# A second mixer in another order, with GpSimd adding up the squares of its norms

**Profiler page.** One profiled execution on the slowest core, in us unless ns is written; L12 is line 12 of the kernel. 1 busy time (PEld: TensorE's weight loads), 2 busy tenths in 40 slices (PEclk: granted clock), 3 DMA queues, 4 the chain that ended last, 5 costly groups with the idle time before them and its releaser, 6 DMA issues. The chain is left out here.

```text
span 1220.9 us, 22708 instructions
## 1 busy us (share of the span) xinstructions
PE 1155.2 (95%) x8522; PEld 1054.0 (86%) x8522; DVE 813.0 (67%) x1638; ACT 591.9 (48%) x1088; POOL 92.1 (8%) x92
## 2 busy tenths in 40 slices
PE   5999999998998999999999989999999979989998
PEld 5998999988997998988899978788787769888788
DVE  4747767669886865656665754566767657675785
ACT  4746454562232443434343544555565546555563
POOL 1302210003231000000000000000000000001000
PEclk9999999999998999999999999999999989889999
DMA  7563544443323553488886771222212215322210
GB/s 272 205 192 123 174 158 154 157 138 122 121 87 105 185 173 100 142 307 308 286 284 212 270 279 52 70 70 70 70 53 70 69 53 165 113 87 87 69 53 36
DMA packets 48060, 175.02 MB, mean 143 GB/s; under 512 B 5392, under 2 KB 5520, under 8 KB 47568
## 3 DMA queue, kind: packets, MB, share of 16 engines
q1 hardware_dynamic: 47088, 168.92, 41.1%
q0 software_dynamic: 864, 4.65, 1.1%
HBM read 172.50 MB, written 1.05 MB: 142 GB/s over the span
## 5 line engine op out<-in xcount | busy, mean ns | idle before, releaser
L1993 DVE TENSOR_TENSOR w_lo<-w_raw,w_hi 128x1024 fp32r<-128x1024 f32 (+1 forms) x272 | 329.7, 1220 | 176.6 <-ACT w_hi L1729 151.5
L1729 ACT CAST w_hi<-w_raw 128x1024 fp32r<-128x1024 f32 (+1 forms) x272 | 274.9, 1036 | 82.7 <-PE lin L1370 55.9
L1368 PE MATMUL lin<-XH,w_hi 128*128 128x256 f32 x448 | 129.1, 288 | 15.4 <-DVE w_lo L1993 15.4
L1369 PE MATMUL lin<-XL,w_hi 128*128 128x256 f32 x448 | 127.5, 285 | 0.0
L1370 PE MATMUL lin<-XH,w_lo 128*128 128x256 f32 x448 | 127.4, 284 | 0.0
L1368 PE MATMUL lin<-NH,w_hi 128*128 128x256 f32 x416 | 120.3, 289 | 0.0
L1369 PE MATMUL lin<-NL,w_hi 128*128 128x256 f32 x416 | 117.6, 283 | 0.0
L1370 PE MATMUL lin<-NH,w_lo 128*128 128x256 f32 x416 | 117.6, 283 | 0.0
L1368 PEld LDWEIGHTS lin<-XH,w_hi 128*128 128x128 f32 x448 | 86.7, 194 | 17.3 <-ACT w_hi L1729 13.9
L1885 ACT ACTIVATE probs<-score,stat 128x512 f32<-128x512 f32 (+1 forms) x88 | 53.0, 607 | 92.1 <-DVE stat L2319 68.9
L1368 PEld LDWEIGHTS lin<-NH,w_hi 128*128 128x128 f32 x416 | 79.6, 191 | 12.6 <-issue 12.6
(11 more groups left out here) (406 smaller groups left out, 3149.0 us busy)
## 6 DMA issues: line engine op xcount, KB each, us to landing
w_raw<-in_ada SPq DMA_DIRECT2D x48, 512.0 KB, 4.9
w_raw<-in_w_out SPq DMA_DIRECT2D x32, 512.0 KB, 3.3
w_raw<-in_gate SPq DMA_DIRECT2D x22, 512.0 KB, 5.9
w_raw<-in_up SPq DMA_DIRECT2D x22, 512.0 KB, 3.8
w_raw<-in_ffn_out SPq DMA_DIRECT2D x16, 512.0 KB, 4.1
w_raw<-in_q SPq DMA_DIRECT2D x16, 512.0 KB, 4.2
w_raw<-in_z SPq DMA_DIRECT2D x16, 512.0 KB, 3.3
w_raw<-in_k SPq DMA_DIRECT2D x10, 512.0 KB, 3.4
```

Source lines behind the costliest of these rows:

```text
L1368: nc.tensor.matmul(bank[:, 0:W], wh, moving(H, kk), start=first, stop=False)
L1369: nc.tensor.matmul(bank[:, 0:W], wh, moving(L, kk), start=False, stop=False)
L1729: scal.copy(w_hi[:, i % HL, 0:n], raw[:, tile["i"] % RAW, 0:n]).then_inc(w_hi_ready, 1)
L1993: vec.tensor_sub(w_lo[:, i % HL, 0:n], raw[:, tile["i"] % RAW, 0:n], w_hi[:, i % HL, 0:n].bitcast(F32)).then_inc(w_lo_ready, 1)
```

**Timings so far.**

| | before |
|---|---|
| time, median of 3 runs (lowest, highest) | 1222.55 us (1221.6, 1223.28) |
| profiled execution: its time, its span | 1222.68 us, 1220.9 us |
| TensorE products, busy | 1155.2 us (95%) |
| VectorE, busy | 813.0 us (67%) |
| ScalarE, busy | 591.9 us (48%) |
| GpSimd, busy | 92.1 us (8%) |
| TensorE clock granted, mean | 0.981 of full speed |
| VectorE, busy tenths from 977 us, slices of 30.5 us | 6 7 6 5 7 6 7 5 7 8 5 |

**Reference program.**

```python
def rms_norm(x, g):                       # also without g, per head
    return x * rsqrt(mean(x * x, -1) + 1e-6) * g

for i in range(2):                        # x: 256 tokens, xc: 256 context tokens
    shift, scale, gate = adaln(c, ada_w[i], ada_b[i])          # and the same of c_ctx
    h  = rms_norm(x,  pre_g[i]) * (1 + scale)  + shift
    hc = rms_norm(xc, pre_g[i]) * (1 + cscale) + cshift
    # i == 0, 8 heads: q, k, v, z = h @ a_w_in; rotary q, k; keys are tokens and context
    #   o = softmax(q1 k1) v - lam * softmax(q2 k2) v
    #   y = (rms_norm(o, subln_g) * (1 - lam_init) * silu(z)) @ w_out[0], for x and xc
    # i == 1, 8 query heads on 2 key heads: q, k normed per head, rotary
    #   y = (softmax(q k) v * silu(z)) @ w_out[1], for x alone
    x = x + gate * rms_norm(y, post_g[i])
    if i == 0:
        xc = xc + cgate * rms_norm(yc, post_g[i])
```

**Change tried.** The attention's first scores come ahead of the second query tile and of the residual's last norm. The gate's silu is computed as 0.5 z (1 + tanh(z/2)): the tanh (`zbend`) and its product with the head (`zmix`) stand in the attention's fills, for tokens and context together, and only the split in two parts (`zsplit`) is left for later. The turns of heads 6 and 7 stand between the k blocks of the three tiles side by side. The preparation of the last layer's operands is spread over three tiles, and the rotations of queries 3 to 7 move into the last attention. Of each of the four norms, square 0 goes straight into `sq_sum`, GpSimd adds squares 1 to 6 to it, and TensorE multiplies that sum and square 7 by ones: two blocks a norm.

```diff
@@ own_sq: the squares of NY and NQ
             s = new_sq(N, k, src, N["w"] // P, DT)
             s["after"] = after
+            if k == 0:
+                s["into"] = N["sum"]
             steps.append(("sqa", s))
-            own_late.append(s)
+            if k == DT - 1:
+                own_late.extend((N["sum"], s))
+            elif k:
+                steps.append(("sq2add", s))
@@ GpSimd
+                if kind == "sq2add":
+                    pool.wait_ge(sq2_ready, s["m"] + 1)
+                    if s["k"] > 1:
+                        pool.wait_ge(sq2_added, s["added_before"])
+                    total = sq_sum[:, s["N"]["sum"]["slot"], :]
+                    nc.gpsimd.tensor_tensor(total, total, sqr2[:, s["m"] % 4, :], ALU.add).then_inc(sq2_added, 1)
@@ TensorE, sq
-                    pe.wait_ge(sq_added, s["added"])
+                    pe.wait_ge(sq2_added if own else sq_added, s["added"])
@@ ScalarE, square
-                    if m >= 4:
-                        act.wait_ge(sq2_used, m - 3)
-                    scal.activation(sqr2[:, m % 4, 0:W], src, ACT.Square).then_inc(sq2_ready, 1)
+                    dst, old = sqr2[:, m % 4, 0:W], s.get("before")
+                    if "into" in s:
+                        dst = sq_sum[:, s["into"]["slot"], :]
+                        act.wait_ge(sum_used, sums_before)
+                        if s["into"]["again"]:
+                            act.wait_ge(sum2_used, (NY, NQ)[s["into"]["slot"]][0]["sum"]["used"])
+                    elif old is not None:
+                        act.wait_ge(sq2_added if "added" in old else sq2_used, old["added"] if "added" in old else old["used"])
+                    scal.activation(dst, src, ACT.Square).then_inc(sq2_ready, 1)
@@ the attention of the first layer
         rope_2(Q2, 0)
+        rope_2(K2, 0)
         values_2(0)
-        bc_step(N5)
-        n_res[0] += 1
-        steps.append(("final", {"N": N5, "res_n": n_res[0], "shifted": ops2[-1]}))
-        rope_2(K2, 0)
-        wide_2("q_2", 1, Q2)
...
+        def between_scores():
+            bc_step(N5)
+            wide_2("q_2", 1, Q2)
+            n_res[0] += 1
+            steps.append(("final", {"N": N5, "res_n": n_res[0], "shifted": ops2[-1]}))
...
+        bends = {(3, 2): 0, (4, 2): 1, (5, 2): 2, (6, 2): 3, (7, 0): 4, (7, 1): 5, (7, 2): 6}
+        mix_at = {(4, 0): 0, (5, 0): 1, (6, 0): 2, (7, 0): 3, (7, 1): 4, (7, 2): 5}
@@ from the attention's end to w_out0
         head_square(DA_HEADS - 1)
+        gate_half(0, 0)
         head_scale(DA_HEADS - 2)
         rt_step(sub[DA_HEADS - 1])
-        head_turn(DA_HEADS - 2)
         steps.append(("ahead", {}))
-        for t in range(8):
-            if t == 2:
-                head_scale(DA_HEADS - 1)
-                head_turn(DA_HEADS - 1)
+        turns = [{"h": DA_HEADS - 2}, {"h": DA_HEADS - 1}]
+        steps.append(("headback", turns[0]))
+        bend(7)
+        gate_half(0, 1)
+        gate_half(0, 2)
+        head_scale(DA_HEADS - 1)
+        steps.append(("headback", turns[1]))
+        gate_half(0, 3)
+        mix(6)
+        for t in (4, 5, 6):
             gate_half(0, t)
+        mix(7)
+        gate_half(0, 7)
...
-                together("w_out0", range(3))
+                together("w_out0", range(3))[0]["between"] = {1: turns[0], 4: turns[1]}
@@ TensorE, side_by_side
                 for k in range(DT):
+                    if k in first.get("between", {}):
+                        headturn(first["between"][k])
@@ beside: what stands between the tiles of w_out0 and q_3
             if i == 0:
                 rt_step(NY[st])
-            elif i == 1:
-                bc_step(NY[st])
-            elif i < 5:
-                for k in range(3 * (i - 2), min(DT, 3 * (i - 1))):
+            elif i < 4:
+                if i == 1:
+                    bc_step(NY[st])
+                steps.append(("cast", {}))
+                for k in range(3 * (i - 1), min(DT, 3 * i)):
                     add_y(st, k)
-            elif i == 5:
+            elif i == 4:
                 rt_step(NQ[st])
-            elif i == 6:
-                norm_q(st)
+            else:
+                if i == 5:
+                    norm_q(st)
+                steps.append(("cast", {}))
+                for _ in range(2 if i == 7 else 1):
+                    steps.append(q_pieces[st].pop(0))
@@ the last attention
+                if 3 <= t + 2 < GQ_HEADS:
+                    rope_q(t + 2)
@@ VectorE
+            def zmix(s):
+
+                t, r = s["t"], rot[:, s["slot"] % 2, :]
+                dve.wait_ge(z_bent, t + 1)
+                dve.wait_ge(head_back, t + 1)
+                chain(vec.scalar_tensor_tensor(r, r, 1.0, K2[:, t, :], ALU.add, ALU.mult))
+                vec.scalar_tensor_tensor(Q2[:, t, :], r, 0.5, Q2[:, t, :], ALU.mult, ALU.mult).then_inc(z_mixed, 1)
+
+            def zsplit(s):
+
+                t = s["t"]
+                dve.wait_ge(z_mixed, t + 1)
+                two_parts(s["H"][:, t, :], s["L"][:, t, :], s["O"][:, t, :]).then_inc(gate_used, 1)
```

More of the change, by code:

```diff
@@ L183, in program @@
         sq_added, sum_used = sem("sq_added"), sem("sum_used")
+        sq2_added, sum2_used = sem("sq2_added"), sem("sum2_used")
         sq2_ready, sq2_used = sem("sq2_ready"), sem("sq2_used")
@@ L202, in program @@
         silu_2 = sem("silu_2")
+        z_bent, z_mixed = sem("z_bent"), sem("z_mixed")
         spread_ready, y_squared, y_gained, y_mean, y_root = (sem(n) for n in ("spread_ready", "y_squared", "y_gained", "y_mean",
@@ L280, in together @@
                 s["members"] = members
+            return members
         def operand(H, L, wide=False, ops=None):
@@ L428, in ada_turn, with attention @@
             steps.append(("adaturn", {"g": g}))
-        def attention(new_units, fill, fill_first=False, ahead=False):
+        def attention(new_units, fill, fill_first=False, ahead=False, lead=None):
             todo = []
@@ L452, in attention @@
                 steps.append(("score_exp", u))
+            if lead:
+                lead()
             prev = None
@@ L940, in gate_early, with bend, mix @@
             lin_step("z_2", t, DT, True, W2, 2 * T, ("act", K2))
+        mixed = []
+        def bend(t):
+            mixed.append({"t": t, "slot": len(rot_uses), "g": lin_of["z_2", t]})
+            rot_uses.append(("zm", t + 1))
+            steps.append(("zbend", mixed[t]))
+        def mix(t):
+            steps.append(("zmix", mixed[t]))
+        bends = {(3, 2): 0, (4, 2): 1, (5, 2): 2, (6, 2): 3, (7, 0): 4, (7, 1): 5, (7, 2): 6}
+        mix_at = {(4, 0): 0, (5, 0): 1, (6, 0): 2, (7, 0): 3, (7, 1): 4, (7, 2): 5}
         def fill_da():
@@ L945, in fill_da @@
             fills[0] += 1
+            if (h, part) in mix_at:
+                mix(mix_at[h, part])
             if part == 1 and h >= 1:
@@ L966, in fill_da @@
                 gate_early(len(z_early))
+            if (h, part) in bends:
+                bend(bends[h, part])
             if part == 1 and h >= 2:
                 head_turn(h - 2)
-        attention([c for h in range(DA_HEADS) for c in head_da(h)], fill_da, True)
+        attention([c for h in range(DA_HEADS) for c in head_da(h)], fill_da, True, False, between_scores)
         def gate_half(st, t):
@@ L973, in gate_half @@
             n_z[0] += 1
[L974 to L977, removed]
+            steps.append(("zsplit", {"t": t, "O": Q2[:, :, half], "H": ZH[:, :, half], "L": ZL[:, :, half]}))
         assert len(z_early) == DA_HEADS
         head_square(DA_HEADS - 1)
+        gate_half(0, 0)
         head_scale(DA_HEADS - 2)
         rt_step(sub[DA_HEADS - 1])
-        head_turn(DA_HEADS - 2)
         steps.append(("ahead", {}))
-        for t in range(8):
-            if t == 2:
-                head_scale(DA_HEADS - 1)
-                head_turn(DA_HEADS - 1)
+        turns = [{"h": DA_HEADS - 2}, {"h": DA_HEADS - 1}]
[8 more added lines that the diff above has]
+        for t in (4, 5, 6):
             gate_half(0, t)
+        mix(7)
+        gate_half(0, 7)
         NY = [new_norm(D, T, pt_bank), new_norm(D, T, sc_bank[0])]
         NQ = [new_norm(D, T, o_bank), new_norm(D, T, sc_bank[1])]
+        for slot, pair in enumerate((NY, NQ)):
+            for st, N in enumerate(pair):
+                N["sum"] = {"N": N, "k": 0, "K": DT, "slot": slot, "tts": T // P, "again": st}
         ops3 = []
@@ L1011, in add_y @@
             own_sq(NQ[st], k, res[:, k, :], ("res", r))
+        q_pieces = [[], []]
         def norm_q(st):
             bc_step(NQ[st])
+            at = len(steps)
             shift_step(NQ[st], 1, st, XC if st else X2, W3H, W3L, out_pos)
+            q_pieces[st].extend(steps[at:])
+            del steps[at:]
             ops3.append([n_op[0] - DT + k + 1 for k in range(DT)])
@@ L1057, in finish, with rope_q @@
             if late["t"] is not None:
-                rope_step(QB[:, late["t"], :], 64, tab2[:, 2, :], tab2[:, 3, :], late["g"])
```

(56 more changed lines are left out.)

**Estimate beforehand.** TensorE was taken to bound the kernel from 830 us to the end. 10.7 + 4 + 1.5 + 1.5 + 1.5 - 1.5 = 17.7 us gained, so 1205 us, 8 in 10 between 1197 and 1212.

**Outcome.** The edit cost 0.75% of the run time.

The changed kernel took 1231.4 us (median; 1230.34 to 1232.21) against 1222.55 us before: 1.0075 times the time before, with a 95% interval of 1.0063 to 1.0087. It is 8.9 us slower, where 17.7 us less was forecast.

What follows compares the result with a forecast made beforehand.

Steps and rivals of the forecast that it cites:

- The sums taken from TensorE: Four norms: TensorE gets two blocks of squares each instead of eight; 24 fewer at 0.45 us, a gain of 10.7 us.
- TensorE bounds this stretch: From 830 us to the end the chain of waits was read as almost all TensorE work.
- idle GpSimd hides its adds: In the norms, GpSimd is nearly idle and the eighth square goes straight to TensorE, so its adds were expected hidden.
- The rotations moved into the last attention: Five query rotations and their VectorE time enter the last attention, VectorE 50 to 80% busy there; charged 1.5 us.
- The waits closed: Before the second mixer's output projection, TensorE goes on near 987.5 instead of 991.6; 4 us net.
- The term for the clock: Output projection's start: after the long wait products start 0.21, then 0.12 us apart, costing some 2.1 us; 1.5 counted as gain.
- The spread of the next operand's preparation: Spreading the preparation of the next operand may give 1.5 us.
- the waits for squares: TensorE's waits for squares, 2.1 us in sum from 830 us on, of which 1.5 should go.
- The way to slower: Last attention becomes bound by VectorE; late GpSimd adds hold up TensorE's sums and residuals: 1228 us; slower had chance 0.03.

**Why the prediction was wrong.**

**The main cause.** The changed kernel took 1231.4 us instead of 1222.55 because two parts of the change cost some 12 us each, and together more than all the rest earned. With the squares summed by TensorE again, and nothing else undone, it took 1219.1 us: GpSimd's part costs 12.3 us. With ScalarE's half of the five moved rotations put one step earlier, and nothing else undone, it took 1219.5 us: the place of the rotations costs 11.9 us. The account by the traces: without GpSimd's part the re-timed layer is 16.4 us ahead of the kernel before, shortly before the last attention, where VectorE reads the sums of the last key head; GpSimd's part takes 12.1 us of that; the attention then takes 5 x (10.08 - 7.52) = 12.8 us more. -16.4 + 12.1 + 12.8 = 8.5 us, of the 8.9 measured. These are single executions, which at 745 us, ahead of every change, lie up to 0.7 us apart.

**The sums taken from TensorE (forecast: 24 blocks of 0.45 us, a gain of 10.7 us).** The blocks did go: 96 instructions fewer. The step that failed was "TensorE bounds this stretch", and with it that idle GpSimd hides its adds: instead of a gain of 10.7 us there was a loss of 12.3.

- VectorE's chain of residuals and ScalarE's squares behind it set when the sum of the first norm of the new x is complete. TensorE came to it at 1029.4 and waited 5.5 us; with all eight blocks on TensorE the last residual ended at 1031.3, and TensorE came to its last blocks at 1033.8, when they were ready. So by the traces part of the blocks had only filled time in which TensorE would have waited; no run took the blocks away without the adds.
- The adds lengthened that very chain, from 9.2 to 12.8 us for its eight residuals. Beside them a residual add took 0.85 us instead of 0.42, and a weight split 1.76 instead of 1.22. With 24 adds that nobody reads, and all sums on TensorE, the kernel took 1227.0 us against 1219.1 without them. The Trainium skill states a cause for this on its page "SBUF — State Buffer", in the section "SBUF: two separate sides": VectorE and GpSimd share a pair of ports under an exclusive lock, and a VectorE operation with two inputs from SBUF stands still while a GpSimd operation that reads SBUF holds it. This trace agrees for the residual adds (0.42 to 0.85 us), which have two such inputs.
- The lower clock came behind the waits. In the 5.5 us before the sum TensorE did nothing, and its products then started 0.21 us apart (1037.40, 1037.61) instead of 0.12. From 983 to 1106 us the granted clock was 0.85 of full speed in the changed kernel and 0.96 with the sums on TensorE; 2.4 GHz is full speed, 1.2 GHz the lower level.

How the cost is made up can be estimated from these two traces. From the last products of the attention before the output projection to that reading of the last key head's sums, the changed kernel takes 133.2 us and the one with the sums on TensorE 121.8. TensorE's waits there are 19.4 us in sum instead of 6.8, which is 12.6 more, and its work is 10.7 us less. Of the 11.4 us this explains 1.9, and some 9.5 are left for products at the lower clock. It is an estimate: no run changed the waits without the clock. GpSimd's adds alone, with no sum waiting for them, cost 5 to 8 us, and there too the clock was lower (0.93 against 0.96); why it fell there is not shown.

**The rotations moved into the last attention (forecast: a charge of 1.5 us, since VectorE is 50 to 80% busy there).** This term was mis-sized: it measured 11.9 us. A busy share says how much work fits, not where. VectorE runs its own list in order, so the three operations of a rotation ahead of the reciprocal made it wait for ScalarE's half of the rotation, 2.36 us in each such head, and a loop from scores to probabilities to scores again grew from 7.52 to 10.08 us. From 1140 to 1190 us VectorE was busy for 35.4 us, less than the 39.6 us before. The Trainium skill's page "Perfetto Trace Analysis", section "Tensor Engine Instruction (MATMUL, LD_WEIGHTS)", states that ScalarE, VectorE and GpSimd are strict FIFO. The trace agrees: the reciprocal's input was ready near 1150.6, and it ran at 1153.20. In the kernel before, the moved rotations alone cost 10.7 us (1233.8 us); with ScalarE's half a step earlier the same operations left a head at 7.62 us.

**The waits closed (forecast: 4 us of waiting and 1.5 us of clock at the start of the output projection).** The waits went much as forecast: two of 7.8 us in sum, for the turns of heads 6 and 7, became one of 4.4 us for a weight split. The longest, 6.4 us, was that of head 7's turn and not, as the prediction read it, of head 6's, whose wait was 1.4 us. The term for the clock failed: behind the shorter wait products started 0.21 us apart from 985.25 to 990.7 us, as long as before (992.4 to 997.2). The projection's first result was copied 5.8 us earlier (996.93 against 1002.74), but 2.3 us of that is the attention's earlier end.

**A gain that the sum left out.** The attention's first scores, put ahead of other work, had no term. Near 785 us, where only this had acted, the same copy of values comes at 782.54 instead of 785.45, in an execution that at 745 us was 0.3 us behind: a gain of some 3 us. In the kernel before with the rotations alone moved, which keeps the old order there, it is absent.

**The spread of the next operand's preparation and the waits for squares (3 us together).** From that first result to the reading of the last key head's sums the kernel without GpSimd's part gained 9.7 us (6.7 us ahead at the one, 16.4 at the other). This holds the two terms, a higher clock (0.97 against 0.87 from 1055 to 1106 us) and the rotations leaving that stretch, which the sum had not counted; how it divides is not shown. Putting all rotations back beside GpSimd's adds delayed the attention by 4.8 us, but taking five out of the kernel before brought it forward by only 0.9.

**The way to slower.** The prediction's strongest way to slower, at 1228 us, named both places: late adds that hold up TensorE, and a slower last attention. For the attention its mechanism was another, as it called it bound by VectorE, which was less busy there than before; and slower got a chance of 0.03.

**What to carry to other kernels.**

Work taken from the busiest engine is worth its duration only where no other engine's chain ends later; follow the chain that feeds the moved sum before counting the saving. Before putting work into a gap of an in-order engine, write down what stands behind it in that engine's list and what the new work waits for: five rotations cost 11.9 us in one order and nearly nothing in another. Elementwise adds on a nearly idle GpSimd were not free here, with VectorE at work beside them.

**What was not expected of the hardware.**

GpSimd's adds of 128x256 took 0.72 to 1.72 us (median 0.91, 24 adds), and VectorE's operations beside them took longer: residual adds up to twice their time, a cast with a single tensor input up to three times (0.28 to 0.83 us). A kernel with 24 adds that nobody reads was 7.9 us slower than without them, though TensorE waited only 1.1 us longer in the stretch with the adds.
